# Six RWKV projections and a low-rank matrix: from plain fp32 products to weights split into high and low parts

### What is the reference?

```python
xx = _token_shift(h) - h
xr, xw, xk, xv, xa, xg = [h + xx * mu[i] for i in range(6)]
r = (xr @ w_r).astype(f32)
k = (xk @ w_k).astype(f32)
v = (xv @ w_v).astype(f32)
w = -jax.nn.softplus(-(w0 + jnp.tanh(xw @ w1) @ w2).astype(f32)) - 0.5
a = jax.nn.sigmoid((a0 + (xa @ a1) @ a2).astype(f32))
g = jax.nn.sigmoid(xg @ g1) @ g2
kk = heads(k * k_k.astype(f32))
kk = kk / jnp.maximum(jnp.sqrt(jnp.sum(kk * kk, axis=-1, keepdims=True)), 1e-12)
k = k * (1.0 + (a - 1.0) * k_a.astype(f32))
decay = jnp.exp(-jnp.exp(w))
...
_, ys = lax.scan(_rwkv7_step, state0, xs)
y = ys.transpose(1, 0, 2, 3)
...
bonus = jnp.sum(rh * kh * r_k.astype(f32), axis=-1, keepdims=True) * vh
y = (y + bonus.reshape(b, s, d)).astype(h.dtype)
return (y * g) @ w_o, v_first
```

### Which lines change?

Of the k chunks, 5, 6 and 7 are split as in the FFN (whi by ScalarE, wlo by GpSimd), and TensorE makes three passes with key_hi and key_lo, which ScalarE and VectorE make of variant 0. Chunk 4 stays plain and runs first, though it now comes third in the stream. Of the r chunks, 1, 2 and 3 and the third low-rank matrix are "summed": ScalarE writes the high part and minus the high part, and a DMA issued by GpSimd adds the fp32 chunk from HBM onto the second. Chunk 0 of r stays plain; the order of r is now 1, 2, 0, 3, with r_hi and r_lo made of variant 4. Some semaphores are merged (`x_kept` and `x_back` into `x_moved`, `idle_filled` into `eps_ready`), which the cut diff leaves out.

```diff
--- before.py
+++ after.py
@@ -64,9 +64,12 @@
 FOX_ORDER = [0, 8, 1, 2, 3, 9, 4, 5, 10, 6, 7]
-RWKV_ORDER = [("rw", 0, j) for j in (4, 5, 6, 7)] + [("lora", 0, 0), ("lora", 0, 1)] + \
-    [("rw", 0, j) for j in (0, 1, 2, 3, 8)] + [("lora", 0, 2)] + [("rw", 0, j) for j in (9, 10, 11)] + [("rw_o", 0, j) for j in range(4)]
+RWKV_ORDER = [("rw", 0, j) for j in (5, 6, 4, 7, 1)] + [("lora", 0, 0), ("lora", 0, 1)] + \
+    [("rw", 0, j) for j in (2, 3, 0, 8)] + [("lora", 0, 2)] + [("rw", 0, j) for j in (9, 10, 11)] + [("rw_o", 0, j) for j in range(4)]
 MIX1_SPLIT = [("w_in", 0, j) for j in (9, 2, 3, 10)]
+RWKV_SPLIT = [("rw", 0, j) for j in (5, 6, 7)]
+SUMMED = [("rw", 0, 1), ("rw", 0, 2), ("rw", 0, 3), ("lora", 0, 2)]
+R_ORDER = (1, 2, 0, 3)
 STAGES = [("ffn", 0), ("mix1", 0), ("ffn", 1), ("rms", 0), ("fox", 0), ("ffn", 2), ("rwkv", 0), ("ffn", 3)]
@@ -195,8 +198,8 @@
     PLAIN = {c for name, c in CH.items()
-             if name[0] in ("w_in", "rw") and name not in MIX1_SPLIT or name in (("lora", 0, 0), ("lora", 0, 1))}
-    used_after = {("lora", 0, 2): CH[("rw", 0, 11)] + 0.5, **{("w_out", 0, j): CH[("w_in", 0, 1)] + 0.1 * (j + 1) for j in range(3)}}
+             if name[0] in ("w_in", "rw") and name not in MIX1_SPLIT + RWKV_SPLIT + SUMMED or name in (("lora", 0, 0), ("lora", 0, 1))}
+    used_after = {("rw", 0, 4): CH[("rw", 0, 5)] - 0.5, ("rw", 0, 1): CH[("lora", 0, 1)] + 0.5, ("rw", 0, 3): CH[("rw", 0, 0)] + 0.5, ("lora", 0, 2): CH[("rw", 0, 11)] + 0.5, **{("w_out", 0, j): CH[("w_in", 0, 1)] + 0.1 * (j + 1) for j in range(3)}}
     use_order = sorted(range(NCH), key=lambda c: used_after.get(names[c], c))
@@ -204,7 +207,10 @@
         SLOT[CH[name]] = (CH[("w_out", 0, 3)] + free) % SPLIT
-    LOWS = list(itertools.accumulate(int(c not in PLAIN) for c in range(NCH)))
+    SLOT[CH[("rw", 0, 7)]] = SLOT[CH[("rw", 0, 4)]]
+    SLOT[CH[("rw", 0, 1)]], SLOT[CH[("rw", 0, 2)]], SLOT[CH[("rw", 0, 3)]] = (SLOT[CH[("rw_o", 0, j)]] for j in (0, 2, 1))
+    SLOT[CH[("lora", 0, 2)]] = SLOT[CH[("rw_o", 0, 2)]]
+    LOWS = list(itertools.accumulate(int(c not in PLAIN and names[c] not in SUMMED) for c in range(NCH)))
     ctx = ExitStack()
@@ -228,9 +234,15 @@
             f_hi, f_lo = f_both[:, 0, :, :], f_both[:, 1, :, :]
-            below.enter_context(nc.sbuf_tensor("between", [P, H_AT - 2 * KT * TOK], F32))
+            below.enter_context(nc.sbuf_tensor("below_keys", [P, KT * TOK], F32))
+            key_hi = below.enter_context(nc.sbuf_tensor("key_hi", [P, KT, TOK], F32R))
+            key_lo = below.enter_context(nc.sbuf_tensor("key_lo", [P, KT, TOK], F32R))
+            below.enter_context(nc.sbuf_tensor("between", [P, 2 * KT * TOK], F32))
+            r_hi = below.enter_context(nc.sbuf_tensor("r_hi", [P, KT, TOK], F32R))
+            below.enter_context(nc.sbuf_tensor("below_h", [P, H_AT - 8 * KT * TOK], F32))
             hhi = below.enter_context(nc.sbuf_tensor("hhi", [P, KT, TOK], F32R))
             hlo = below.enter_context(nc.sbuf_tensor("hlo", [P, KT, TOK], F32R))
+            r_lo = below.enter_context(nc.sbuf_tensor("r_lo", [P, KT, TOK], F32R))
         arena = sb("arena", [P, ARENA])
@@ -294,10 +306,26 @@
+        def slot_used(c):
+            return max((USE[b] + 1 for b in range(c) if SLOT[b] == SLOT[c] and b not in PLAIN), default=0)
+        def summed_highs(eng, c):
+            slot = SLOT[c]
+            eng.wait_ge(raw_loaded[c % RAW], 16 * (c // RAW + 1))
+            eng.wait_ge(chunk_used, slot_used(c))
+            nc.scalar.activation(whi[:, slot, :], raw[:, c % RAW, :], ACT.Copy).then_inc(s("sum_highs"), 1)
+            nc.scalar.activation(wlo[:, slot, :], raw[:, c % RAW, :], ACT.Copy, scale=-1.0).then_inc(s("sum_highs"), 1)
+        def summed(c):
+            return SUMMED.index(names[c]) + 1
         def high(eng, c, i=None):
...
             loaded, slot = 16 * (c // RAW + 1), SLOT[c]
-            used = max((USE[b] + 1 for b in range(c) if SLOT[b] == slot and b not in PLAIN), default=0)
+            used = slot_used(c)
             eng.wait_ge(raw_loaded[c % RAW], loaded if i is None else loaded + 32 * i)
@@ -324,7 +352,9 @@
                 while self.next <= min(c, NCH - 1):
-                    if self.next not in PLAIN:
+                    if names[self.next] in SUMMED:
+                        summed_highs(self.eng, self.next)
+                    elif self.next not in PLAIN:
                         high(self.eng, self.next)
@@ -865,7 +895,7 @@
                 if i is None:
-                    highs.upto(c + 5)
+                    highs.upto(c + 4 if (f, g) == (2, GROUPS - 1) else c + 5)
                 else:
@@ -957,7 +987,7 @@
         PROJ = {}
-        for name_ in names:
+        for name_ in (names[c_] for c_ in use_order):
             if name_[0] in ("w_in", "hy_w_in", "rw") and name_ != FOX_NARROW:
@@ -998,11 +1028,13 @@
                 plain_loaded(eng, c)
+            elif name in SUMMED:
+                eng.wait_ge(s("low_summed"), 16 * summed(c))
             else:
...
                 eng.wait_ge(bank_read[6 + q % 2], q // 2)
-            form(c % RAW if c in PLAIN else c % SPLIT, 6 + q % 2, **kw).then_inc(chunk_used, 1)
+            form(c % RAW if c in PLAIN else SLOT[c], 6 + q % 2, **kw).then_inc(chunk_used, 1)
@@ -2312,10 +2344,16 @@
+        def mixed(v, k):
+            return 8 * v + k + 1 + (4 if v else 0) + (4 if v == 5 else 0)
         def variant_used(eng, v):
...
                 eng.wait_ge(s("rw_first"), v)
+            elif v == 0:
+                eng.wait_ge(chunk_used, USE[CH[RW(4)]] + 1)
             else:
@@ -2334,13 +2372,20 @@
             eng.wait_ge(S["rows_scaled"], 1)
-            eng.dma_start(kept_x, x[:, :, :].rearrange("p m d -> p (m d)")).then_inc(s("x_kept"), 16)
+            eng.dma_start(kept_x, x[:, :, :].rearrange("p m d -> p (m d)")).then_inc(s("x_moved"), 16)
             for b in range(4):
...
+            for b in range(4):
+                eng.wait_ge(s("rw_mixed"), 2 * b + 2)
+                nc.scalar.activation(key_hi[:, 2 * b:2 * b + 2, :], variant_x[0][:, 2 * b:2 * b + 2, :], ACT.Copy).then_inc(s("rw_sq"), 1)
+                if b == 0:
+                    highs.upto(CH[RW(6)])
+            highs.upto(CH[RW(7)])
             def root(b):
@@ -2348,6 +2393,8 @@
                 name = RW(4 + j)
+                if j == 3:
+                    highs.upto(CH[RW(1)])
                 projected(eng, name)
@@ -2356,10 +2403,14 @@
                 root(b)
+            highs.upto(CH[RW(2)])
...
             nc.scalar.activation(lw[64:128, 0, :], psum[64:128, 0, 256:512], ACT.Copy).then_inc(s("rw_lw"), 1)
+            for b in range(4):
+                eng.wait_ge(s("rw_mixed"), mixed(4, 2 * b + 1))
+                nc.scalar.activation(r_hi[:, 2 * b:2 * b + 2, :], variant_x[0][:, 2 * b:2 * b + 2, :], ACT.Copy).then_inc(s("rw_sq"), 1)
             eng.wait_ge(s("rw_first"), 3)
@@ -2374,16 +2425,16 @@
-            for j in range(4):
+            highs.upto(CH[RW(3)])
+            for place, j in enumerate(R_ORDER):
                 name = RW(j)
-                highs.upto(CH[name] + 2)
                 projected(eng, name)
...
                 read(nc.scalar.activation(rr[:, 2 * j:2 * j + 2, :], bank2(proj_bank(name)), ACT.Copy), name)
-                if j == 0:
+                if place == 0:
                     eng.wait_ge(s("rw_before"), 1)
                     nc.scalar.activation(sw, sw, ACT.Exp, scale=-DECAY).then_inc(s("rw_exp"), 1)
-                if j == 1:
+                if place == 1:
                     eng.wait_ge(s("rw_before"), 2)
@@ -2531,6 +2582,11 @@
             nc.vector.tensor_copy(stat[:, 6:7], stat[:, 5:6]).then_inc(S["rms_scale"], 1)
+            for b in range(4):
+                eng.wait_ge(s("rw_sq"), b + 1)
+                k = slice(2 * b, 2 * b + 2)
+                nc.vector.tensor_tensor(key_lo[:, k, :], variant_x[0][:, k, :], key_hi[:, k, :].bitcast(F32), ALU.subtract)\
+                    .then_inc(s("rw_mixed"), 1)
@@ -2546,16 +2602,22 @@
-            mix_variant(1)
             for j in range(4):
...
                     nc.vector.tensor_scalar(kk[:, k, :], kx[:, k, :], V_AT("k_k", k), None, ALU.mult).then_inc(s("rw_kk"), 1)
+                if j < 2:
+                    mix_variant(j + 1)
                 if j == 2:
                     unit_kk(0)
-            for v in (2, 3, 4):
+            for v in (3, 4):
                 mix_variant(v)
+            for b in range(4):
+                eng.wait_ge(s("rw_sq"), 9 + b)
+                k = slice(2 * b, 2 * b + 2)
+                nc.vector.tensor_tensor(r_lo[:, k, :], variant_x[0][:, k, :], r_hi[:, k, :].bitcast(F32), ALU.subtract)\
+                    .then_inc(s("rw_mixed"), 1)
             for b in range(1, 4):
@@ -2582,7 +2644,7 @@
             eng.wait_ge(s("rw_kx"), 4)
-            eng.wait_ge(s("rw_mixed"), 48)
+            eng.wait_ge(s("rw_mixed"), mixed(5, 7))
             for k in range(8):
@@ -2797,20 +2859,20 @@
```

(75 more changed lines are left out.)

### What did one profiled run look like?

One profiled execution on the slowest core, in us unless ns is written; L12 is line 12 of the kernel. 1 busy time (PEld: TensorE's weight loads), 2 busy tenths in 40 slices (PEclk: granted clock), 3 DMA queues, 4 the chain that ended last, 5 costly groups with the idle time before them and its releaser, 6 DMA issues.

```text
span 1241.5 us, 23255 instructions
## 1 busy us (share of the span) xinstructions
PE 1224.7 (99%) x9716; PEld 1069.0 (86%) x9716; DVE 528.6 (43%) x825; ACT 607.3 (49%) x793; POOL 763.4 (61%) x192
## 2 busy tenths in 40 slices
PE   8999999999999999999999999999999999999998
PEld 6888887788988888899898888888888998888887
DVE  4232234655342233342533233255968635422333
ACT  7454444445464444584565444432332455644442
POOL 3988880252388888676379888810035425788884
PEclk9999999999999999999999999999999999999999
DMA  7655554244255555544246555533442013555552
GB/s 294 216 187 200 179 193 147 103 172 143 101 198 200 178 198 189 205 173 160 79 153 215 178 199 186 186 128 110 148 168 94 4 37 122 185 203 179 193 198 72
DMA packets 30588, 200.97 MB, mean 162 GB/s; under 512 B 3376, under 2 KB 5296, under 8 KB 6832
## 3 DMA queue, kind: packets, MB, share of 16 engines
q1 hardware_dynamic: 27776, 195.59, 44.8%
q10 hardware_dynamic: 2736, 4.26, 1.0%
HBM read 197.75 MB, written 2.10 MB: 161 GB/s over the span
## 4 chain that ended last, share of the span: by engine, by line
PE 92%; DVE 3%; ACT 2%; issue 1%; POOL 1%; DMA 1%; SPq 0%; POOLq 0%; DVEq 0%
PE psum L346 25%; PE psum L348 13%; PE psum L337 10%; PE psum L339 10%; PE psum L338 10%; PE psum L979 8%; PE psum L992 3%; PE psum L2921 1%; POOL wlo L3267 1%; PE psum L2801 1%; PE psum L2937 1%; PE psum L334 1%; PE psum L2820 1%; PE psum L592 1%; PE psum L335 1%
## 5 line engine op out<-in xcount | busy, mean ns | idle before, releaser
L3267 POOL TENSOR_TENSOR wlo<-raw,whi 128x2048 fp32r<-128x2048 f32 x158 | 727.2, 4608 | 375.2 <-ACT whi L307 326.8
L346 PE MATMUL psum<-f_both,whi 128*128 128x512 f32 x1408 | 492.2, 393 | 1.7 <-DVE wlo L692 1.7
L307 ACT ACTIVATE whi<-raw 128x2048 fp32r<-128x2048 f32 x157 | 300.5, 1915 | 221.6 <-PE psum L348 169.4
L348 PE MATMUL psum<-f_both,wlo 128*128 128x256 f32 x1408 | 393.7, 280 | 0.0
L346 PEld LDWEIGHTS psum<-f_both,whi 128*128 128x128 f32 x1408 | 264.3, 188 | 60.4 <-DVE wlo L692 2.3
L348 PEld LDWEIGHTS psum<-f_both,wlo 128*128 128x128 f32 x1408 | 264.6, 188 | 1.5
L337 PE MATMUL psum<-whi,ahi 128*128 128x512 f32 x352 | 137.4, 390 | 0.3 <-POOL wlo L3267 0.3
L339 PE MATMUL psum<-whi,alo 128*128 128x512 f32 x352 | 137.0, 389 | 0.0
L338 PE MATMUL psum<-wlo,ahi 128*128 128x512 f32 x352 | 136.9, 389 | 0.0
L902 DVE TENSOR_TENSOR psum<-psum,arena 128x512 f32<-128x512 f32 x43 | 30.1, 700 | 241.8 <-ACT arena L618 241.7
L918 DVE TENSOR_TENSOR alo<-arena,ahi 128x512 fp32r<-128x512 f32 x44 | 95.2, 2163 | 31.7 <-ACT ahi L851 31.7
(11 more groups left out here) (408 smaller groups left out, 1414.0 us busy)
## 6 DMA issues: line engine op xcount, KB each, us to landing
raw<-stream SPq DMA_DIRECT2D x182, 1024.0 KB, 4.9
con<-consts SPq DMA_DIRECT2D x1, 1376.0 KB, 14.3
x<-x_in SPq DMA_DIRECT2D x1, 1024.0 KB, 5.1
raw<-stream SPq DMA_DIRECT2D x2, 512.0 KB, 7.3
kept_x<-x ACTq DMA_DIRECT2D x1, 1024.0 KB, 3.9
x<-kept_x ACTq DMA_DIRECT2D x1, 1024.0 KB, 4.8
out<-x SPq DMA_DIRECT2D x4, 256.0 KB, 2.0
arena<-gm_w_s ACTq DMA_DIRECT2D x1, 512.0 KB
```

The costliest lines, as they stand in the source:

```text
L307: nc.scalar.activation(whi[:, slot, :], raw[:, c % RAW, :], ACT.Copy).then_inc(high_made, 1)
L346: nc.tensor.matmul(psum[:, bank, :].rearrange("p (a n) -> p a n", a=2), whi[w], f_both[:, :, k, :], start=k == 0, stop=False, skip_group_c ...
L348: return nc.tensor.matmul(psum[:, bank, 0:TOK], wlo[w], f_hi[:, k, :], start=False, stop=k == KT - 1, skip_group_check=True)
L3267: nc.gpsimd.tensor_tensor(part(wlo[:, slot, :]), part(raw[:, c % RAW, :]), part(whi[:, slot, :]).bitcast(F32), ALU.subtract)\
```

### What were the times without the change?

| what | value |
|---|---|
| time, median of 3 runs | 1243.45 us (1243.26 to 1245.73) |
| profiled execution | 1243.26 us, span 1241.5 us |
| PE busy | 1224.7 us (99%) |
| PE weight loads (PEld) | 1069.0 us (86%) |
| POOL, ACT, DVE busy | 763.4, 607.3, 528.6 us (61, 49, 43%) |
| chain that ended last | PE 92%, DVE 3%, ACT 2% |
| HBM read | 197.75 MB |

### What was expected?

The VectorE chain ahead of ScalarE's r-bank reads was taken to bound v's start: 1.1 us of gain less 1 to 4 us of GpSimd blocking, mostly a small loss, with some chance of milder blocking: 1244.0 us, range 1240.0 to 1247.5.

### Did it help?

The edit cost 0.79% of the run time.

The changed kernel takes 1253.35 us (median of 4, 1252.27 to 1254.92) against 1243.36 us for the kernel before: a ratio of 1.0079, 95% interval 1.0063 to 1.0095. It is about 10 us slower. The profiled execution took 1254.92 us with a span of 1253.0 us.

What follows compares the result with a forecast made beforehand.

Steps and rivals of the forecast that it cites:

- What TensorE saves: RWKV projections: a split chunk takes 5.8 us against about 6.9 plain, 1.15 us less; three k and three r save 6.9.
- The saving on the r chunks: r projections: three split r chunks save TensorE time, but little of it was expected to reach the end.
- What sets the start of v: Before v: ScalarE reads r banks between exponentials waiting for VectorE's chain; v starts earlier only as that chain moves, beyond 0.5 us slack.
- 0.6 and 1.1 without the blocking: Chain before v: 3.4 us from k chunks less 2.8 for r_lo leaves 0.6; with the 0.5 slack, 1.1 us gain.
- the blocking of VectorE by GpSimd: First kk, about 836 us: lows of chunks 6 and 7 (4.5 us each) delay square sums, giving back 1 to 4 us.
- the two 1.9 us highs: ScalarE: each summed chunk adds two highs of 1.9 us to its work.
- r_lo: VectorE ahead of unit_kk: four subtractions of some 0.7 us each, 2.8 us against the gain.
- The adding DMAs: Loads of the summed chunks: each has 15 us or more and should be hidden.
- 0.5 us of slack: r bank before v: read until 896.6 us, wanted by the fourth r chunk at about 897.1, so 0.5 us.

### Why was the prediction wrong?

The prediction was 1244.0 us with a range of 1240.0 to 1247.5; the kernel takes 1253.35 us, against 1243.36 before.

The main cause: two GpSimd subtractions of the change hold a pair of short VectorE instructions for 8.88 us, and TensorE stands still for 5.65 us behind them. With these two subtractions nearly left out the kernel took 1245.57 us, 7.8 us less. Below, the k half is the split of three k chunks by ScalarE and GpSimd, the r half that of three r chunks and the low-rank matrix with adding DMAs.

- **What TensorE saves: right.** A plain chunk takes about 6.9 us; a split one was forecast at 5.8 us by the pace of other three-pass products. The first split k chunk ran from 834.0 to 840.0 us. The saving on the three k chunks moves the chain, as forecast: with the lows nearly left out the mixing of r's input started 3.4 us earlier than in the kernel before (862.11 instead of 865.55 us). The saving on the r chunks is lost in front of the banks, as forecast too: TensorE waits 3.36 us there in the changed kernel.
- **What sets the start of v: right; what follows behind v: not seen.** ScalarE reads the r banks between exponentials that wait for VectorE's chain of three unit_kk, kx, scan and scaling of kk. Forecast was that the v chunks move with this chain. In the changed kernel the chain came 8.0 us later (first reciprocal 877.19 us instead of 869.17) and v 7.6 us later; with the lows nearly left out they were 0.7 and 1.1 us earlier than in the kernel before, where the prediction had 0.6 and 1.1 without the blocking. What failed beside it is the step from v to the end: it was taken that the time moves as v does. With v 1.1 us early that kernel still took 1.7 us more than the kernel before; about 3 us are lost behind v.
- **The step that failed: the blocking of VectorE by GpSimd, named and mis-sized.** The forecast was that the lows of k chunks 6 and 7 hold VectorE's kk, that "its square sum then holds TensorE 2 us or more, and the next again", and "That gives back 1 to 4 us". The two GpSimd lows (the subtractions that make the low parts of the weights) of k chunks 6 and 7 ran back to back for 9.1 us and each held one kk instruction of VectorE until its end: 8.88 us for 0.6 us of work, and 5.65 us of standing TensorE. The next pair of kk was not held at all (0.60 us). With 64 columns instead of 2048 in these two lows, and nothing else changed, the kernel took 1245.57 us: 7.8 of the 10 us hang on them, where 1 to 4 were forecast. That one held instruction lasts about as long as the GpSimd one had been seen in the trace before (4.09 us); that the second instruction of the same pair falls behind the second low was not summed. The Trainium skill, page "SBUF — State Buffer", section "SBUF: two separate sides", says that GpSimd and, for some of its instructions, VectorE share one port pair under an exclusive lock, not a split of the bandwidth, and that the loser waits for the whole instruction; the 4.37 and 4.58 us of the two kk, beside lows of about 4.5 us, agree.
- **Missing from the sum: TensorE's clock.** From 844.2 us, still in the 5.65 us gap, to 851.0 us the granted clock was 0.50, that is 1.2 in place of 2.4 GHz. With twelve idle products in the gap it stayed at 1.00, the lows and the held kk being the same, and the chain came 2.5 us earlier; that kernel took 1248.77 us, 4.6 less, of which about 2 us are a wait behind v that was absent for a reason no run shows. The Trainium skill, page "TensorE: Matmul & The Clock Gate", section "What's actually happening", gives a half-rate and a full-rate state and no level between; the windows of this case with no change of the clock inside, 0.50 and 1.00, agree.
- **Missing from the sum: ScalarE in program order.** The forecast counted the two 1.9 us highs (ScalarE's copies) of each r chunk that is split but not where they stand. Those of r chunk 2 wait for its load, and tanh and r_hi (the high part of r's input) are behind them. In the whole change this cost only 0.9 us, since the k half had delayed the chain already. With the k chunks plain again it cost 6.60 us, and that kernel took 1253.78 us; with these highs moved behind r_hi it took 1246.6 us.
- **r_lo (the low part of r's input): right in length.** Its four subtractions took 2.50 us (2.8 forecast). Left out, they gave back 1.0 us only (1252.34 us), because VectorE then waited 1.78 us for ScalarE's last sigmoids. These in turn waited 2.34 us for all products of r chunk 1, which they do not need: a semaphore count goes by the order of the stream, and the change uses r chunk 1 in another order.
- **The adding DMAs: nearly hidden.** A megabyte takes a median of 10.9 us to land against 4.8 us for a plain load. "15 us or more" was enough in the changed kernel, where TensorE did not wait for one. It waited 1.1 us for a plain load of a v chunk. All six kernels with adding DMAs have such a wait (0.7 to 1.1 us), the kernel before and the one with the k half alone have none; the plain loads between 855 and 925 us took a median of 6.7 us in the changed kernel and 4.9 in each of those two.
- **Sum, from the traces.** The k phase ends 4.6 us late (5.65 of gap and about 2.5 of half clock, less the 3.4 saved on three chunks); r_lo adds 2.5 and the wait for r_hi 0.9: 8.0 us on the chain, and 7.6 at v, as 0.5 us of slack is used up. Later come a 1.1 us wait for a load, a 1.9 us wait with no releaser in the solve and smaller ones, to 11.5 us of span for the profiled pair; that execution is 1.6 us above the median.

What stays open: the 1.9 us "issue" wait, one in which the profile shows nothing that TensorE waits for. It stands in the solve of the changed kernel and of five of its variants (1.4 to 2.0 us, at two different places of the program) and is missing in the kernel before and in the one with twelve more matmuls. No run was made for it. Open too is what the kernel would take with the count of the sigmoids put right.

### What carries over to other kernels?

An engine that is 99% busy in a stretch need not be what sets its end: before making it faster, look for the bank or buffer it hands over, who frees that, and how much slack is left; here it was half a microsecond. When work is added to GpSimd, list the VectorE instructions that may start while it runs, and count each as long as the GpSimd instruction it falls behind; back-to-back GpSimd instructions catch a pair one after the other. Put prefetch work of an in-order engine behind what is ready now, and if TensorE has to wait for some microseconds in front of long work, filling the wait with idle products can pay by itself (here 2.5 us on the chain). When the order of use of a stream changes, go through every wait that counts the chunks used, those for other data too.

### What did the runs show that was not expected?

- Filling a 5.65 us wait with useless products made the kernel faster, 1248.77 us instead of 1253.35; about 2.5 us are the clock, the rest is not explained.
- The two halves of the change cost 4.5 us (k) and 9.9 us (r and low-rank) alone and 10 us together. The load of r chunk 2 landed at 867.8 us with both halves and at 868.4 with the second alone; ScalarE waited 0.53 us for it in the one and 6.24 in the other, because the k half had already made ScalarE 5 us late. One delay hid in the other.
- The same solve, with the same products, had a wait of 1.4 to 2.0 us that came and went with changes far ahead of it.
- The sigmoids' count of used chunks, unchanged in the text of the program, became a wait of 2.3 us for a chunk that they do not read. It stood beside the chain in the changed kernel and on it as soon as the chain was shorter.
